# Other ring places for modulation chunks, a moved transpose, and a last weight chunk in four transfers

### Which function is being tuned?

```python
sh1, sc1, g1, sh2, sc2, g2 = split(silu(c) @ w_ada[l] + b_ada[l], 6)      # modulation
h = rms_norm(x, norm1_g[l]) * (1 + sc1) + sh1
z = h @ w_in[l]                        # four mixers' inputs, then 4 x 1024 gate logits
...
merged = sum(sigmoid(gate_logits[n]) * (branch[n] @ w_branch[l, n]) for n in range(4))
x = x + g1 * (merged @ w_out[l])
h = rms_norm(x, norm2_g[l]) * (1 + sc2) + sh2
aff = softmax(h @ w_router[l])         # 16 experts choose 16 (prompt) and 32 (sample) rows each
y = (silu(xs @ w_gate[e]) * (xs @ w_up[e])) @ w_down[e] * g
x = x + g2 * scatter(y)
...
y_prompt, y_sample = rms_norm(x, final_norm_g)
```

### What was edited?

The order of the transfers in the gate phase is changed, and ada4 to ada9 all stand in the spare place 6. By the rule that fills places 0 to 2, w4 now follows w6 in place 1 (before: ada5), w5 follows w7 in place 0 (before: ada6), and w8 follows w4 (before: ada7). Places from wb23 on are the same. The second transpose of the last row tile goes ahead of the first half of its logits, and a filler product there is dropped. The last chunk of the last expert in each layer comes in four transfers of 512 KB with a semaphore each, and the down products wait for the quarter that they read. The combination waits for halves of the last expert's scaled rows. The last row tile of the final norm is computed and written in two halves.

```diff
-        order = ["ada0", "ada2", "ada1", "ada3", "w0", "w1", "w2", "w3", "w6", "wb01", "ada4", "w7", "ada5", "w4", "ada6",
-                 "w5", "ada8", "ada7", "w8", "wb23", "ada9", "w9", "w10", "w11", "wo0", "wo1", "ada10", "ada11"]
+        order = ["ada0", "ada2", "ada1", "ada3", "w0", "w1", "w2", "w3", "w6", "wb01", "ada4", "w7", "w4", "ada5", "w5",
+                 "ada6", "w8", "ada7", "ada8", "wb23", "ada9", "w9", "w10", "w11", "wo0", "wo1", "ada10", "ada11"]
...
-        FIXED = {"ada0": 4, "ada2": 5, "ada1": 1, "ada3": 2, "ada11": 5, "ada4": SPARE, "ada8": SPARE, "ada9": SPARE}
+        FIXED = {"ada0": 4, "ada2": 5, "ada1": 1, "ada3": 2, "ada11": 5, **{f"ada{c}": SPARE for c in range(4, 10)}}
...
             def fetch(sp, x, src):
 
                 s, landing = PLACE[x % RING], e_land[x % RING]
-                if s == LOW:
+                if x == NE * PER - 1:
+                    for r in range(4):
+                        sp.dma_start(ring[:, s, r * D:(r + 1) * D], src[:, r * D:(r + 1) * D]).then_inc(tail_land[r], 16)
+                elif s == LOW:
...
                 logits(1, 0)
                 logits(1, 1)
+                transposed(2, 1)
                 logits(2, 0)
-                transposed(2, 1)
-                idle_products(T.at["wo2_0"][0], 1)
                 logits(2, 1)
...
                         dst = A["y_prompt"] if t == 0 else A["y_sample"][:, (t - 1) * P:t * P]
-                        sp.wait_ge(once["fin_y"], i + 1)
-                        sp.dma_start(dst.rearrange("b s d -> (b s) d"), XN[:, t, :]).then_inc(once["fin_out"], 16)
-                    sp.wait_ge(once["fin_out"], TT * 16)
+                        rows = dst.rearrange("b s d -> (b s) d")
+                        if i < TT - 1:
+                            sp.wait_ge(once["fin_y"], i + 1)
+                            sp.dma_start(rows, XN[:, t, :]).then_inc(once["fin_out"], 16)
+                        else:
+                            for half in range(2):
+                                cols = slice(half * CH, (half + 1) * CH)
+                                sp.wait_ge(once["fin_y"], TT + half)
+                                sp.dma_start(rows[:, cols], XN[:, t, cols]).then_inc(once["fin_out"], 16)
...
-                            if k % 4 == 0:
+                            if x == NE * PER - 1:
+                                pe.wait_ge(tail_land[k % 4], l * 16 + 16)
+                            elif k % 4 == 0:
                                 chunk_landed(pe, x)
...
-                    e_copied(pe, g, f"y{GRP-1}")
                     for i, (t, half) in enumerate(COMBINED):
+                        pe.wait_ge(S["ys_half" if t else "yp_half"], base("yp_half") + 2 * g + half + 1)
                         ps = e_open(pe, g, f"cm{i}")
```

More of the change, by code:

```diff
@@ L319, in build @@
                  "pv0 pv1 high_act rest_pool high_dve rest_dve w_high w_rest mask_in dft_in gate_add out_kv n2_sq n2_ms n2_sd n2_rs n2_xn wr_in wrm_ready router_max router_exp wk_prompt aff_ready affg_ready "
-                 "cum_ready sel_ready selg_ready e_pair e_down_half silu_done x_done prompt_part wo_high wo_rest mrg_high mrg_rest").split() + list(OPENING)
+                 "cum_ready sel_ready selg_ready e_pair e_down_half silu_done yp_half ys_half x_done prompt_part wo_high wo_rest mrg_high mrg_rest").split() + list(OPENING)
         land = [sem(f"land{s}") for s in range(NSLOT)]
@@ L324, in build @@
         free = [sem(f"free{b}") for b in range(8)]
+        tail_land = [sem(f"tail_land{r}") for r in range(4)]
         e_full = [sem(f"e_full{b}") for b in range(8)]
@@ L328, in build @@
         PER_LAYER = dict(
-            wo_high=8, wo_rest=8, mrg_high=8, mrg_rest=8, x_mixed=6, b_high=32, b_rest=32, br_high=4, br_rest=4, rest_in=16, grow_in=64, sink_in=16, cache_in=64, nab_in=16,
+            yp_half=8, ys_half=8, wo_high=8, wo_rest=8, mrg_high=8, mrg_rest=8, x_mixed=6, b_high=32, b_rest=32, br_high=4, br_rest=4, rest_in=16, grow_in=64, sink_in=16, cache_in=64, nab_in=16,
             nab_ready=1, u_zero=1, sc_ready=3, dve_step=42, route_step=11, conv_step=62, rope_ready=3, scores_done=6,
@@ L570, in fetch @@
                 else:
+                    assert x < NE * PER - 1
                     sp.dma_start(high_slot if s == HIGH else ring[:, s, :], src).then_inc(landing, 16)
@@ L582, in chunk_landed @@
                 at = x % RING
-                a_layer = len(range(at, NE * PER, RING))
+                a_layer = len(range(at, NE * PER - 1, RING))
                 pe.wait_ge(e_land[at], (32 if PLACE[at] == LOW else 16) * (l * a_layer + x // RING + 1))
@@ L1736, in experts_sync @@
                         dst = A["y_prompt"] if t == 0 else A["y_sample"][:, (t - 1) * P:t * P]
-                        sp.wait_ge(once["fin_y"], i + 1)
-                        sp.dma_start(dst.rearrange("b s d -> (b s) d"), XN[:, t, :]).then_inc(once["fin_out"], 16)
-                    sp.wait_ge(once["fin_out"], TT * 16)
+                        rows = dst.rearrange("b s d -> (b s) d")
[7 more added lines that the diff above has]
+                                sp.dma_start(rows[:, cols], XN[:, t, cols]).then_inc(once["fin_out"], 16)
+                    sp.wait_ge(once["fin_out"], (TT + 1) * 16)
             def experts_tensor(pe):
@@ L1889, in experts_scalar @@
                                                        ps[64 * half + 32:64 * half + 64, :], ACT.Copy)
-                        e_release(ins, f"y{j}")
+                            if j == GRP - 1:
+                                ins.then_inc(S["yp_half"], 1)
+                        if j < GRP - 1:
+                            e_release(ins, f"y{j}")
+                        else:
+                            act.wait_ge(S["yp_half"], base("yp_half") + 2 * g + 2)
+                            act.sem_inc(e_free[E.at[f"y{j}"][0]], 1)
                 nc.scalar.activation(SD[:, 3:4], MS[:, 3:4], ACT.Sqrt)
@@ L1967, in y_copy @@
                                                           GROW[64 * half:64 * half + 32, 1, 1, cols], ALU.mult)
-                        e_release(ins, f"y{j}")
+                            if j == GRP - 1:
+                                ins.then_inc(S["ys_half"], 1)
+                        if j < GRP - 1:
+                            e_release(ins, f"y{j}")
+                        else:
+                            dve.wait_ge(S["ys_half"], base("ys_half") + 2 * g + 2)
+                            dve.sem_inc(e_free[E.at[f"y{j}"][0]], 1)
                     for j in range(GRP):
@@ L2005, in experts_vector @@
                         dve.wait_ge(S["op_rs"], stood(l + 1, "op_rs") + i + 1)
-                        nc.vector.scalar_tensor_tensor(XN[:, t, :], X[:, t, :], RS[:, t:t + 1], GROW[:, 0, 0, :], ALU.mult,
-                                                       ALU.mult).then_inc(once["fin_y"], 1)
+                        for cols in ((slice(0, D),) if i < TT - 1 else (slice(0, CH), slice(CH, D))):
+                            nc.vector.scalar_tensor_tensor(XN[:, t, cols], X[:, t, cols], RS[:, t:t + 1], GROW[:, 0, 0, cols], ALU.mult,
+                                                           ALU.mult).then_inc(once["fin_y"], 1)
             return dict(
```

### What does the profiler show before the change?

One profiled execution on the slowest core, in us unless ns is written; L12 is line 12 of the kernel. 1 busy time (PEld: TensorE's weight loads), 2 busy tenths in 40 slices (PEclk: granted clock), 3 DMA queues, 4 the chain that ended last, 5 costly groups with the idle time before them and its releaser, 6 DMA issues.

```text
span 1670.0 us, 20051 instructions
## 1 busy us (share of the span) xinstructions
PE 1557.3 (93%) x8363; PEld 956.0 (57%) x8363; DVE 524.9 (31%) x864; ACT 490.0 (29%) x908; POOL 353.6 (21%) x196
## 2 busy tenths in 40 slices
PE   7999999999999999799799999999999998988986
PEld 4998889984333343242269978899633433423322
DVE  3734454633121121121159244545411211212013
ACT  4444454433112020121153545434320211211212
POOL 1654355820000000000035634468000000000000
PEclk9999999999999999999999999999999999999999
DMA  9643452279999999999994425525799999999995
GB/s 380 243 156 110 199 202 101 105 318 425 428 426 426 426 427 427 428 427 427 422 388 168 156 102 202 202 77 232 327 423 426 426 427 428 427 427 427 427 427 233
DMA packets 52097, 536.71 MB, mean 321 GB/s; under 512 B 13584, under 2 KB 13992, under 8 KB 20008
## 3 DMA queue, kind: packets, MB, share of 16 engines
q1 hardware_dynamic: 52008, 535.43, 77.7%
HBM read 533.05 MB, written 2.36 MB: 321 GB/s over the span
## 4 chain that ended last, share of the span: by engine, by line
PE 68%; DMA 24%; DVE 3%; ACT 2%; issue 1%; POOL 1%; SPq 0%; DVEq 0%; ACTq 0%
PE psum L961 22%; PE psum L1800 16%; DMA ring<-in_w_e_down 14%; PE psum L1829 8%; DMA ring<-in_w_e_gu 8%; PE psum L1225 4%; PE psum L1157 3%; PE psum L1768 3%; PE psum L1846 2%; PE psum L701 2%; DMA ring<-in_w_ada 1%; DMA ring<-in_w_in 1%; PE psum L1125 1%; PE psum L695 1%; PE psum L1104 1%
## 5 line engine op out<-in xcount | busy, mean ns | idle before, releaser
L961 PE MATMUL psum<-HTH,WSR 128*128 128x384 f32 x1536 | 413.0, 341 | 8.4 <-ACT arena L1360 6.1
L1800 PE MATMUL psum<-ring,arena 128*64 128x512 f32 x1504 | 339.7, 596 | 28.1 <-DMA ring<-in_w_e_gu 26.7
L961 PEld LDWEIGHTS psum<-HTH,WSR 128*128 128x128 f32 x1536 | 280.3, 188 | 22.2 <-issue 11.6
L893 POOL TENSOR_TENSOR WSR<-ring,WSR 128x1024 fp32r<-128x1024 f32 x92 | 220.2, 2394 | 260.7 <-ACT WSR L1245 260.7
L961 PE MATMUL psum<-HTL,WSR 128*128 128x384 f32 x768 | 259.2, 337 | 0.0
L1800 PEld LDWEIGHTS psum<-ring,arena 128*64 128x64 f32 x1504 | 103.4, 137 | 233.0 <-issue 186.1
L1977 DVE TENSOR_TENSOR arena<-arena,psum 64x512 f32<-64x512 f32 x64 | 44.1, 690 | 503.6 <-PE psum L1800 315.5
L1829 PE MATMUL psum<-ring,arena 128*64 128x512 f32 x864 | 193.5, 596 | 5.2 <-DMA ring<-in_w_e_down 5.2
L1245 ACT ACTIVATE WSR<-ring 128x1024 fp32r<-128x1024 f32 x96 | 101.7, 1059 | 299.7 <-PE psum L961 289.2
L961 PEld LDWEIGHTS psum<-HTL,WSR 128*128 128x128 f32 x768 | 144.8, 189 | 0.1
L1883 ACT ACTIVATE arena<-psum 64x512 f32<-64x512 f32 x64 | 37.6, 588 | 348.5 <-PE psum L1800 348.3
(11 more groups left out here) (221 smaller groups left out, 1730.7 us busy)
## 6 DMA issues: line engine op xcount, KB each, us to landing
ring<-in_w_e_gu SPq DMA_DIRECT2D x94, 2048.0 KB, 31.2
ring<-in_w_e_down SPq DMA_DIRECT2D x54, 2048.0 KB, 31.2
ring<-in_w_ada SPq DMA_DIRECT2D x24, 2048.0 KB, 13.1
ring<-in_w_in SPq DMA_DIRECT2D x22, 2048.0 KB, 8.0
arena<-in_w_e_gu SPq DMA_DIRECT2D x22, 1536.0 KB, 29.2
arena<-in_w_e_gu SPq DMA_DIRECT2D x12, 2048.0 KB, 29.8
arena<-in_w_e_down SPq DMA_DIRECT2D x10, 2048.0 KB, 31.5
C<-in_w_e_gu SPq DMA_DIRECT2D x22, 512.0 KB, 31.0
```

What stands on the lines that cost most here:

```text
L893: nc.gpsimd.tensor_tensor(WSR[:, 1, i % 2], part_src(i), WSR[:, 0, i % 2].bitcast(F32), ALU.subtract).then_inc(S["w_rest"], 1)
L961: ins = nc.tensor.matmul(ps[:, 0:TOK], WSR[:, w, i % 2, k, :], x[:, k, :], start=(k == 0 and w == 0 and x is HTH), stop=(k == KT - 1 and w ...
L1800: ins = nc.tensor.matmul(pb[half][64 * m:64 * m + 64, :], XE[:, k, j, :], w[:, half * CH:(half + 1) * CH], start=(k == 0), stop=(k == KT - 1))
```

### What were the times without the change?

| | before |
|---|---|
| median of 3 runs | 1673.03 us (1672.55 to 1674.01) |
| profiled execution | 1671.89 us, span 1670.0 us |
| TensorE products busy | 1557.3 us, 93% |
| VectorE, ScalarE, GpSimd busy | 31%, 29%, 21% |
| granted TensorE clock, mean | 0.996 |
| DMA, mean over the span | 321 GB/s |
| DMA in the expert phases | about 427 GB/s |

### What did the forecast say?

TensorE was taken to bound the gate phases and the stream of expert weights the expert phases. Gains of 7.9 + 2.7 + 0.4 = 11.0 us took 1673.0 us to 1662.0 us, range 1658.5 to 1666.0.

### What happened to the run time?

Faster: a run takes 0.51% less time than it did.

The changed kernel took 1665.23 us (median of 5 runs, 1664.14 to 1665.69) against 1673.08 us before: 7.85 us less, ratio 0.9949, 95% interval 0.9935 to 0.9964, so between 6.0 and 10.9 us (by the mean times, 1665.1 against 1673.7 us, 8.6 us less). The forecast was 11.0 us less. The profiled execution took 1665.69 us, its span 1663.9 us.

The account below looks back on a forecast made before the run.

Parts of the forecast that it names:

- its three terms: Gate phases 7.9 us from the transfer order, end 2.7 us from four transfers, halved output rows and combine waits 0.4 us.
- The stall's price: Gate phases of both layers: removing the stall for projection weights w4 was to gain 7.9 us.
- layer 1's part: Gate phase of layer 1: it loses at least 6.1 - 3.3 = 2.8 us to the wait for w4.
- ada7 now queues behind w8, with some two steps to spare: Gate phases, new order: ada7 behind w8 still lands in time, no new late chunk, so no loss counted.
- its way to a slower kernel: Gate phases: ada7 behind w8 lands a whole 8 us transfer late in both layers, 16 us lost, about 1678 us; slower 0.03.
- three quarters of the last 16 down products: End of the kernel: with the last chunk in four transfers, these products run under the stream, gaining 2.7 us.
- The halved copies and rows: End of the kernel: halved output rows and combine waits give perhaps 0.4 us by estimate.
- The layer crossing: Between the layers: four transfers of the last chunk are worth nothing, since TensorE there already waits for ada transfers.
- The routing: Routing stretch: the transposition between logits shortens it, but the stream mostly covers it, so nothing counted.

### Why was the prediction partly right?

The kernel became faster for the main reason given, the changed order of the transfers, and 1665.2 us lies in the range. But the forecast of 1662.0 us was 3.2 us too low: two of its three terms were too large and one too small, and one of its reasons was a misreading that changed nothing.

- **The main cause is the order of the transfers.** Before, w4, a chunk of projection weights, could be issued only when TensorE had used ada5, a modulation chunk, which stood in its ring place; ScalarE waited for it, and TensorE waited for ScalarE, 6.1 us in sum over the two layers. With the new order and places alone the kernel took 1668.95 us against 1673.02 us (ratio 0.9969, 0.9956 to 0.9981); with everything but them it took 1672.9 us against 1674.29 us (0.9993, 0.9984 to 1.0001), and the waits were 6.5 us in sum.
- **The stall's price was about right, 7.9 us forecast against 8.2 us, but layer 1's part was luck.** With w4 moved and no new wait made (ada7 issued ahead of w8, the next chunk of projection weights) the gate phase became 5.0 us shorter in layer 0 and 3.2 us in layer 1. In layer 0 before, TensorE waited 3.3 us, yet the stretch was 5.1 us longer than an undisturbed one, because the granted clock fell behind the wait (0.54 from 171 to 174 us) and the next 24 products took 5.99 us instead of 4.17. Comparing whole stretches gives this price, the wait alone does not. For layer 1 the forecast had only the wait, at least 2.8 us; in the profile before, the clock stayed at 1.00 there. With the old order and all else changed, it fell in layer 1 too (0.55 from 994 to 997 us), and that gate phase took 199.35 us, 5.1 us more than without the stall.
- **The step that failed in the gate phase: "ada7 now queues behind w8, with some two steps to spare".** With the change the gate phases gave only 5.5 us. SyncE issues w8 when GpSimd has split the last tile of w4, at 192.2 us in layer 0, and ada7 behind it, though ada7's own place was free from 184.3 us on. TensorE wants ada7 about 12 us after 192.2; both chunks together take 12.6 us to land there, and 13.1 us in layer 1. TensorE waited 1.1 and 1.5 us. With ada7 ahead of w8 it was issued at 184.4 us, the waits vanish, the gate phases give 8.2 us, and the kernel took 1663.57 us. The forecast had this queue as its way to a slower kernel, with a loss of 16 us, but in its likeliest case it cost nothing. The spare was counted in steps, the transfer was priced alone and not as two in a row, and that ada7 would have to stand behind w8's own wait was not counted. The Trainium skill, "DMA: Bandwidth & Descriptors", section "Anatomy of one DMA — SWDGE (gpsimd) path", gives for transfers from GpSimd a fixed 2.0 us and then 436 GB/s; by it two chunks of 2.1 MB in one go would take an estimated 11.6 us. These transfers go through SyncE's queue, where the trace shows 12.6 and 13.1 us, and the trace decides.
- **The step that failed at the end: three quarters of the last 16 down products, 2.7 us, would run under the stream once the last chunk came in four transfers.** In the trace before, they waited only 0.43 us for the chunk: TensorE was held up until then by the products and copies behind the last gate and up chunk, which had landed about 10 us earlier. Four transfers could save no more than that wait here. In the profiles the stretch to the last down product became 0.4 us shorter, and with the chunk whole again the wait was 0.45 us and the time 1665.21 us against 1665.23 us. The forecast read what ended the last wait, and took the length of the work behind it for the length of the wait. This term and the queue's are the two that made the forecast too low.
- **The halved copies and rows, 0.4 us forecast, are worth 0.8 us** by the profiles; the 0.4 was an estimate with no row behind it. From the last down product to the end it takes 15.49 us instead of 16.28.
- **The layer crossing gives nothing, as forecast.** From the first layer's output product to the second layer's product with the modulation chunk ada4 it takes 621.91 us before and after. But the forecast's reason, that TensorE waits there for modulation chunks because 16 products take 3.13 us instead of 1.85, was a misreading: the trace before shows no such wait between 825 and 870 us, and the granted clock was 0.50 from 848 to 850 us. The chain of the changed kernel goes there through a transfer of projection weights of 23.61 us, with the DMA at 409 GB/s over the crossing (800 to 865 us): there the stream of weights sets the time.
- **The routing, with the moved transpose and without the filler product, gives nothing in the time, as forecast**, though not for one reason only. In layer 0 it became 0.9 us shorter (output product to first expert product 54.65 us instead of 55.55); in layer 1 it became 1.8 us longer (57.32 instead of 55.54), as the granted clock fell. The other kernels bear this out: without the filler the routing took 54.65 us in both cases at a clock of 1.00, and 56.08 to 57.32 us in all six in which it fell. With the filler put back the clock stayed up, the routing took 55.08 us in both layers, and the kernel took 1666.42 us against 1674.29 us before (ratio 0.9956, 0.9942 to 0.9969), no better than the change (0.9949). So the fall did not cost the missing gain.

5.5 + 0.4 + 0.8 = 6.7 us by the profiles stands against 7.85 us by the medians, with an interval from 6.0 to 10.9. The two profiled executions lie closer together than the medians, by 6.2 us: that of the kernel before took 1671.89 us, less than any timed run of it, and in it layer 1's stall came without the low clock; that of the changed kernel, 1665.69 us, was the slowest of its five. Whether its timed runs paid 5.1 us there, no trace shows.

### What carries over to other kernels?

When a chunk's ring place is changed, follow the in-order queue: a transfer behind the moved one is not issued until the place of the moved one is free, even if its own place is, and then lands later by the transfer ahead of it. Its spare time is to be held against the sum of both, from the true issue time. Before splitting a last transfer, look at how long its reader waits for it, not at how much work stands behind it: a transfer that lands just when it is needed gives only that wait. A stall is best priced by the same stretch of work with and without it, as the products behind the wait can run at the lower clock. A clock that fell looks like a wait in a chain: before a long group of products is called a wait, look at the granted clock.

### What did the runs show of the hardware?

- Behind a stall the granted clock can fall, and then the stall costs more than the wait. In layer 0 before, TensorE had been idle for 3.26 us; from 173 to 174 us the clock was 0.50, 1.2 GHz, and 24 products took 5.99 us instead of 4.17.
- The granted clock fell to 0.50 in the routing of one or both layers of all four kernels without the filler product (the change, and the change with ada7 ahead, with the last chunk whole, with the old order): in 6 of 8 routings. With it (the kernel before, the order alone, the filler put back) it stayed at 1.00 in 6 of 6. TensorE was not idle ahead of the fall in layer 1 of the changed kernel: it was busy for 4.93 of 5.00 us with the end of the output product, transposes and the logits' products of 16 columns. At the low clock the 16 modulation products took 3.57 us instead of 1.85. The Trainium skill, "TensorE: Matmul & The Clock Gate", section "What's actually happening", says that the clock has two levels, half and full; the 0.50 and 1.00 agree.
- In the routing of layer 1 the low clock cost little that the runs can show: in those microseconds the stream of expert weights ran at 423 to 436 GB/s, and from that output product to the last down product it took 500.45 to 500.79 us with the fall and the last chunk in four transfers, against 500.20 us with the filler put back. For layer 0 it is not clear: from its output product to the next layer's product with ada4 it took 622.6 to 622.9 us with the fall and 621.0 to 622.7 us without.
- Four transfers of 512 KB in place of one of 2 MB at the end of the stream slowed nothing that shows: the 32 down products ran without a pause, in 7.09 us.
